# Query and conv projections in four column groups of 32 tokens instead of two of 64

**Trace summary.** One profiled execution on the slowest core, in us unless ns is written; L12 is line 12 of the kernel. 1 busy time (PEld: TensorE's weight loads), 2 busy tenths in 40 slices (PEclk: granted clock), 3 DMA queues, 4 the chain that ended last, 5 costly groups with the idle time before them and its releaser, 6 DMA issues.

```text
span 602.0 us, 7668 instructions; the slowest of 8 cores (599.0 to 602.0 us)
## 1 busy us (share of the span) xinstructions
PE 581.2 (97%) x3308; PEld 423.9 (70%) x3308; DVE 275.1 (46%) x350; ACT 171.7 (29%) x233; POOL 105.6 (18%) x64
## 2 busy tenths in 40 slices
PE   7799999999999999999999999999999999999994
PEld 6578888888888888888888887447677357544441
DVE  3847555345353454444434524874961433032213
ACT  5544222132122322222214212852124322222111
POOL 3599995000000000000000000005910000000000
PEclk8889999999999999999999999999999999999998
DMA  7995223232242322422213224695299999999992
GB/s 215 312 324 157 70 94 117 71 127 83 75 135 70 108 102 71 139 71 88 88 36 125 85 73 136 191 317 164 72 293 297 293 347 340 345 342 343 325 341 65
DMA packets 18164, 106.08 MB, mean 176 GB/s; under 512 B 2769, under 2 KB 3921, under 8 KB 6098
## 3 DMA queue, kind: packets, MB, share of 16 engines
q1 hardware_dynamic: 18128, 105.59, 54.1%
q10 hardware_dynamic: 2, 0.00, 0.0%
HBM read 105.32 MB, written 0.26 MB: 175 GB/s over the span
## 4 chain that ended last, share of the span: by engine, by line
PE 87%; DMA 7%; DVE 3%; issue 1%; ACT 0%; SPq 0%; DVEq 0%; ACTq 0%
PE bank L1205 23%; PE bank L1206 22%; PE bank L1207 22%; PE bank L1219 10%; PE bank L1213 7%; DMA w_raw<-in_weights 5%; PE bank L1256 3%; DMA hT<-in_xT 2%; DVE n_lo L833 1%; DVE w_lo L1177 1%; PE bank L1272 0%; PE bank L1278 0%; DVE o_r L829 0%; DVE h_own L914 0%; DVE mixed_mem L966 0%
## 5 line engine op out<-in xcount | busy, mean ns | idle before, releaser
L1205 PE MATMUL bank<-n_hi,w_hi 128*128 128x512 f32 x384 | 152.8, 398 | 6.2 <-DVE w_lo L1177 6.2
L1206 PE MATMUL bank<-n_lo,w_hi 128*128 128x512 f32 x384 | 151.5, 395 | 0.0
L1207 PE MATMUL bank<-n_hi,w_lo 128*128 128x512 f32 x384 | 151.1, 393 | 0.0
L817 DVE TENSOR_TENSOR w_lo<-w_raw,w_hi 128x2048 fp32r<-128x2048 f32 (+1 forms) x37 | 84.3, 2280 | 35.0 <-ACT w_hi L477 35.0
L1205 PEld LDWEIGHTS bank<-n_hi,w_hi 128*128 128x128 f32 x384 | 73.2, 191 | 25.1 <-issue 6.6
L477 ACT ACTIVATE w_hi<-w_raw 128x2048 fp32r<-128x2048 f32 (+1 forms) x37 | 68.7, 1859 | 71.9 <-PE bank L1207 66.5
L1207 PEld LDWEIGHTS bank<-n_hi,w_lo 128*128 128x128 f32 x384 | 73.3, 191 | 15.7
L1206 PEld LDWEIGHTS bank<-n_lo,w_hi 128*128 128x128 f32 x384 | 73.1, 190 | 15.3 <-issue 0.2
L1205 PE MATMUL bank<-h_hi,w_hi 128*128 128x512 f32 x176 | 68.6, 390 | 1.7 <-issue 1.7
L1207 PE MATMUL bank<-h_hi,w_lo 128*128 128x512 f32 x176 | 68.5, 389 | 0.0
L1206 PE MATMUL bank<-h_lo,w_hi 128*128 128x512 f32 x176 | 68.5, 389 | 0.0
(11 more groups left out here) (200 smaller groups left out, 570.3 us busy)
## 6 DMA issues: line engine op xcount, KB each, us to landing
w_raw<-in_weights SPq DMA_DIRECT2D x94, 1024.0 KB, 13.5
hT<-in_xT SPq DMA_DIRECT2D x4, 512.0 KB, 8.7
w_raw<-in_weights SPq DMA_DIRECT2D x4, 256.0 KB, 9.9
memT_raw<-in_memT SPq DMA_DIRECT2D x1, 1024.0 KB, 27.1
w_raw<-in_weights SPq DMA_DIRECT2D x2, 512.0 KB, 4.2
mem_raw<-in_mem SPq DMA_DIRECT2D x1, 1024.0 KB, 11.7
const<-in_constants SPq DMA_DIRECT2D x1, 352.5 KB, 15.4
out_yT<-y SPq DMA_DIRECT2D x1, 256.0 KB, 2.6
```

The lines of the kernel that those rows point to most:

```text
L817: dve.tensor_tensor(w_lo[s][:, 0:w], w_raw[s][:, 0:w], w_hi[HI_SLOT[n]][:, 0:w].bitcast(F32), ALU.subtract).then_inc(w_lo_dve, 1)
L1205: pe.matmul(dst, w[0], x[0], start=first, stop=False)
L1206: pe.matmul(dst, w[0], x[1], start=False, stop=False)
L1207: return pe.matmul(dst, w[1], x[0], start=False, stop=last)
```

**Timings so far.**

| | before |
|---|---|
| time, median of 3 (lowest to highest) | 604.51 us (603.78 to 645.03) |
| time of the profiled execution | 603.77 us |
| its span, slowest core | 602.0 us (all: 599.0 to 602.0) |
| PE busy | 581.2 us (97%) |
| DVE / ACT / POOL busy | 275.1 / 171.7 / 105.6 us |
| DMA moved | 106.08 MB |
| chain that ended last | PE 87%, DMA 7%, DVE 3% |
| six projection tiles (L1256) | first start 383.4 us, last start 403.4 us, 80 records |
| DMA share, 383.4 to 404 us | 0.91 |
| DMA share, 404 to 430 us | 0.43 |
| DMA share, 430 to 460 us | 0.83 |
| DMA share, 460 to 480 / 480 to 500 / 500 to 550 us | 0.96 / 1.01 / 1.00 |
| granted TensorE clock, 375 to 550 us | 1.00 |

**Computes.**

```python
def hybrid_mixer(n, cos, sin, w_in, ...):
    proj = n @ w_in                                  # (512, 1024) @ (1024, 2560)
    conv_in, q, k, v = jnp.split(proj, [1024, 1536, 2048], axis=-1)
    a, g = jnp.split(conv_in, 2, axis=-1)            # 512 columns each
    u = a * jax.nn.sigmoid(g)
    u = causal_depthwise_conv(u, conv_w, conv_b)     # width 31: 30 tokens of history
    u = jax.nn.silu(layer_norm(u, conv_ln_g, conv_ln_b))
    q = apply_rope(q.reshape(bsz, seq, 8, 64), cos, sin)
    ...
    o = differential_attention(q1, q2, k1, k2, v, lam)
    ...
    return jnp.concatenate([u, o], axis=-1) @ w_out

h = h + 0.5 * swiglu_ffn(rms_norm(h, ffn1_norm), ffn1_w_gu, ffn1_w_down)
h = h + hybrid_mixer(rms_norm(h, mix_norm), ...)
h = h + memory_cross_attention(rms_norm(h, xattn_norm), rms_norm(mem, mem_norm), ...)
h = h + 0.5 * swiglu_ffn(rms_norm(h, ffn2_norm), ffn2_w_gu, ffn2_w_down)
y = rms_norm(h, final_norm)
```

**Change tried.** Each projection matmul takes 32 tokens as stationary operand instead of 64. The convolution gets three column groups (96 tokens, in places 0 to 2 of banks 1 and 2); the two groups of the own tokens' queries both go to place 3, in banks 0 and 3, so that every chunk is summed in one place. The token sums move from bank 3 to bank 7 and get a fifth column for the conv tokens' order, the rows behind are cut to 96 or 64 partitions, and the queries are copied by two activations of 32 partitions instead of one of 128.

```diff
--- before.py
+++ after.py
@@ -55,6 +55,7 @@
 OWN = T // CORES
 OWN0 = T - OWN
 CW = OWN + HALO
+CONV_ROWS = 3 * P // 4
 
 
 GROUP = 4
@@ -305,7 +306,8 @@
         eps, lam_exp, sign = small[:, 0:1], small[:, 1:3], small[:, 3:4]
         da_gain, r_col = small[:, 4:5], small[:, 8:12]
         keep_r, table_in = small[:, 5:6], small[:, 6:7]
-        neg_max, row_sum, inverse, weight = small[:, 12:16], small[:, 16:20], small[:, 20:24], small[:, 24:28]
+        r_conv = small[0:CONV_ROWS, 12:13]
+        neg_max, row_sum, inverse, weight = small[:, 44:48], small[:, 16:20], small[:, 20:24], small[:, 24:28]
         mem_sq, mem_col = small[:, 28:30], small[:, 30:32]
         x_max, x_sum = small[:, 32:34], small[:, 34:36]
 
@@ -498,7 +500,7 @@
             def column_root(phase):
 
                 act.wait_ge(col_stat, phase + 1)
-                act.activation(r_col, bank[:, (4, 3)[phase], 0:TT], ACT.Sqrt, bias=eps, scale=1.0 / D).then_inc(col_std, 1)
+                act.activation(small[:, 8:12 + phase], bank[:, (4, 7)[phase], 0:TT + phase], ACT.Sqrt, bias=eps, scale=1.0 / D).then_inc(col_std, 1)
 
             def copy_rows(kind, b, n):
 
@@ -614,9 +616,11 @@
                         act.wait_ge(own_copied, 1)
                         act.wait_ge(xg_lo_done, 2 * DC)
                         act.wait_ge(w_used, n + 1)
-                        act.activation(q_rows[:, :], bank[:, 0, :], ACT.Copy, scale=SCALE).then_inc(q_copied, 1)
+                        for half, to in enumerate((0, 3)):
+                            act.activation(q_rows[half * 32:(half + 1) * 32, :], bank[3 * 32:P, to, :], ACT.Copy,
+                                           scale=SCALE).then_inc(q_copied, 1)
                         act.wait_ge(col_r, 2)
-                        act.activation(conv_g[:, :], bank[:, 1, :], ACT.Sigmoid, scale=r_col[:, TT - 1:TT]).then_inc(sig_done, 1)
+                        act.activation(conv_g[0:CONV_ROWS, :], bank[0:CONV_ROWS, 1, :], ACT.Sigmoid, scale=r_conv).then_inc(sig_done, 1)
                 elif kind == "k" and i == 0:
                     act.wait_ge(u_turned, 1)
                     act.activation(u_win[:, :, :], bank[:, 1, 0:CC * CW].rearrange("p (c t) -> p c t", c=CC),
@@ -837,7 +841,7 @@
             def token_norm(phase):
 
                 dve.wait_ge(col_std, phase + 1)
-                dve.reciprocal(r_col, r_col).then_inc(col_r, 1)
+                dve.reciprocal(small[:, 8:12 + phase], small[:, 8:12 + phase]).then_inc(col_r, 1)
                 dve.wait_ge(col_r, phase + 1)
                 dve.wait_ge(const_landed, 16)
                 dve.wait_ge(col_stat, phase + 1)
@@ -1035,22 +1039,23 @@
                 elif kind == "p":
                     if i == 3:
                         token_norm(1)
-                        dve.tensor_tensor(keep_r, r_col[:, TT - 1:TT], keep, ALU.mult).then_inc(table_done, 1)
+                        dve.tensor_tensor(keep_r[0:CONV_ROWS, :], r_conv, keep[0:CONV_ROWS, :], ALU.mult).then_inc(table_done, 1)
                     elif i == 4:
                         dve.wait_ge(r_spread, 2)
                         dve.wait_ge(trig_done, 2)
-                        dve.tensor_tensor(ang_c[:, :], ang_c[:, :], bank[:, 3, :], ALU.mult).then_inc(table_done, 1)
-                        dve.scalar_tensor_tensor(out=ang_s[:, :], in0=ang_s[:, :], scalar=rope_sign, in1=bank[:, 3, :],
+                        dve.tensor_tensor(ang_c[:, :], ang_c[:, :], bank[:, 7, :], ALU.mult).then_inc(table_done, 1)
+                        dve.scalar_tensor_tensor(out=ang_s[:, :], in0=ang_s[:, :], scalar=rope_sign, in1=bank[:, 7, :],
                                                  op0=ALU.mult, op1=ALU.mult).then_inc(table_done, 1)
                     elif i == 5:
-                        dve.wait_ge(q_copied, 1)
+                        dve.wait_ge(q_copied, 2)
                         rows_in, rows_out = [t.rearrange("p (s a d) -> p s a d", a=2, d=HD // 2)
-                                             for t in (q_rows[:, :], q_turn[:, :])]
+                                             for t in (q_rows[0:OWN, :], q_turn[0:OWN, :])]
                         for a in range(2):
                             dve.tensor_copy(rows_out[:, :, a, :], rows_in[:, :, 1 - a, :]).then_inc(q_permuted, 1)
                         dve.wait_ge(table_done, 3)
                         dve.wait_ge(sig_done, 1)
-                        dve.scalar_tensor_tensor(out=u_rows[:, :], in0=bank[:, 2, :], scalar=keep_r, in1=conv_g[:, :],
+                        dve.scalar_tensor_tensor(out=u_rows[0:CONV_ROWS, :], in0=bank[0:CONV_ROWS, 2, :],
+                                                 scalar=keep_r[0:CONV_ROWS, :], in1=conv_g[0:CONV_ROWS, :],
                                                  op0=ALU.mult, op1=ALU.mult).then_inc(u_done, 1)
                 elif kind == "k" and i == 0:
                     dve.wait_ge(q_turned, 1)
@@ -1244,17 +1249,18 @@
             def projected(n, m):
 
                 k, kind = PROJECTED[m]
+                w = own_cols(n, m % 4 * 4 * P, 4 * P)
+
+                def columns(to, place, group):
+                    return pe.matmul(bank[place * 32:(place + 1) * 32, to, :], own_n[:, k, group * 32:(group + 1) * 32], w,
+                                     start=k == 0, stop=k == DC - 1)
+
                 if kind == "q":
                     pe.wait_ge(own_n_done, k + 1)
-                    halves, to = (k % 2,), 0
-                else:
-                    halves, to = (1 - k % 2, k % 2), 1 if kind == "conv_g" else 2
-                for a in halves:
-                    first, last, tokens = k == 0, k == DC - 1, slice(a * OWN, (a + 1) * OWN)
-                    if kind == "q":
-                        first, last, tokens = k < 2, k >= DC - 2, slice(OWN, P)
-                    done = pe.matmul(bank[a * OWN:(a + 1) * OWN, to, :], own_n[:, k, tokens],
-                                     own_cols(n, m % 4 * 4 * P, 4 * P), start=first, stop=last)
+                    columns(0, 3, 2)
+                    return columns(3, 3, 3)
+                for place in range(3):
+                    done = columns(1 if kind == "conv_g" else 2, place, place + 1)
                 return done
 
             def sum_over_partitions(dst, chunks):
@@ -1270,6 +1276,11 @@
                     pe.wait_ge(mid_sums, DC - 1)
                 for t in range(TT):
                     last = pe.matmul(bank[:, to, t:t + 1], ss[:, t * P:(t + 1) * P], ones[:, 0:1], start=True, stop=True)
+                if phase:
+                    for place, group in enumerate((1, 2, 3, 0)):
+                        c0 = T - P + group * 32
+                        last = pe.matmul(bank[place * 32:(place + 1) * 32, to, TT:TT + 1], ss[:, c0:c0 + 32], ones[:, 0:1],
+                                         start=True, stop=True)
                 last.then_inc(col_stat, 1)
 
             def spread(phase, to):
@@ -1284,14 +1295,15 @@
                 for turn, t in enumerate((q_rows, q_turn)):
                     for h in range(HEADS):
                         c0 = turn * M + h * OWN
-                        last = in_halves(bank[:, 0, c0:c0 + OWN], t[:, h * P:(h + 1) * P], fold_1)
+                        last = in_halves(bank[:, 0, c0:c0 + OWN], t[0:OWN, h * P:(h + 1) * P], ident[0:OWN, 0:OWN])
                 last.then_inc(q_turned, 1)
 
             def turn_windows():
 
                 pe.wait_ge(u_done, 1)
                 for c in range(CC):
-                    last = in_halves(bank[:, 1, c * CW:(c + 1) * CW], u_rows[:, c * P:(c + 1) * P], ident[:, P - CW:P])
+                    last = in_halves(bank[:, 1, c * CW:(c + 1) * CW], u_rows[0:CONV_ROWS, c * P:(c + 1) * P],
+                                     ident[0:CONV_ROWS, CONV_ROWS - CW:CONV_ROWS])
                 last.then_inc(u_turned, 1)
 
             def scores(h):
@@ -1428,9 +1440,9 @@
                         last = projected(n, m)
                     last.then_inc(w_used, 1)
                     if i == 3:
-                        token_sums(1, 3)
+                        token_sums(1, 7)
                     elif i == 4:
-                        spread(1, 3)
+                        spread(1, 7)
                 elif kind == "k":
                     for j in range(2):
                         for k in range(DC):
@@ -1584,7 +1596,7 @@
     p = np.arange(P)
     token = (np.arange(T) + OWN * (core + 1)) % T
     mask = np.where(token[None, :] <= (OWN * core + p % OWN)[:, None], 0.0, NEG)
-    keep = np.where(OWN * (core + 1) - P + p >= 0, 1.0, 0.0)[:, None]
+    keep = np.where(OWN * (core + 1) - P + p + P // 4 >= 0, 1.0, 0.0)[:, None]
     fold = np.where((p % OWN)[:, None] == np.arange(OWN)[None, :], 1.0, 0.0)
     return np.concatenate([mask, keep, fold, np.eye(P)], axis=1).astype(np.float32)
```

**Effect.** About level: a run takes 0.33% less time than it did.

| | before | after |
|---|---|---|
| median | 604.51 us (11 runs) | 602.38 us (11 runs) |
| profiled execution, its time / span of its slowest core | 603.77 / 602.0 us | 603.15 / 601.4 us |
| projections, from their first matmul to the first key matmul | 20.50 us | 18.23 us |
| records of the projections | 80 | 128 |
| start of the projections to the end of the span, mean of 8 cores | 217.87 us | 215.52 us |

The ratio is 0.9967, 95% interval 0.9958 to 0.9977: the kernel is faster by 2.0 us (1.4 to 2.5). Disturbed executions, in which one die ran at a lower clock, are among the 11 and are left out of the ratio.

What follows compares the result with a forecast made beforehand. TensorE was taken to set the pace in the projections, weights the end. Three turns less save 2.6 us, small sums take back about 0.5, leaving 2.1; about 1.8 us reach the end: 602.7 us, 8 in 10 between 600.5 and 608.0.

Steps and rivals of the forecast that it cites:

- Turns instead of matmuls: Projections, six weight tiles: time follows uses of the busiest column group, 18 instead of 21 at about 0.86 us, 2.6 us less.
- Four at once: Projections on TensorE: four matmuls of 32 columns run at the same time, giving 12, 3 and 3 turns, 18 in all.
- two at once: Projections: the array feeds only two such matmuls whatever their width, 36 to 38 turns, about 618 us; over 2% slower: 0.11.
- The sums: Token sums between the projections: four more small ones take back at most 1.0 us, nearer 0.5 us.
- The spread: Spread of the norm comes at 398.1 instead of 399.35 us; its diagonal is there at 397.80 us, so no new wait.
- The query copies: Behind the projections: the two smaller copies of the queries fit ahead of the turning matmuls; no size given.
- Reaching the end: Weights set the end; their stream's start moves with TensorE, so about 1.8 us of the 2.1 us saved arrives there.

**Why the prediction was right.**

Forecast were 602.7 us (600.5 to 608.0), no change beyond 2%; measured were 602.38 us, 2.0 us (1.4 to 2.5) less than before. The mechanism that was forecast is the one that the runs show; the size of the small sums, the spare time ahead of the spread and the reading of the wait at the end were off.

- **Turns instead of matmuls.** A float32 matmul over 512 columns holds its place, the group of columns that it uses, for a turn of 0.86 us. The prediction counted how often the busiest place is used: 21 turns before, 18 after, 2.6 us less. This is the main cause of the measured gain. The changed kernel shows 10.42 us, 2.98 us and 2.71 us for its 12, 3 and 3 turns (the first four weight tiles, the fifth and the sixth), where 11.31, 3.58 and 3.58 us stood before, together 2.36 us less, or 2.59 us without a wait of 0.23 us. The rise from 40 to 64 matmuls cost nothing.
- **Four at once.** The prediction took this as the likeliest case without a row for it and named two at once as its rival, at 618 us. The trace of the kernel after shows four records in one window at full clock, and no slower turns. That it came out so is not something the rows before could have told. The rival's sum was also too high: two at a time in the order of the kernel, the 64 matmuls make 34 turns and not 36 to 38, by this count about 616 us. With the conv tokens as one matmul of 96 columns, beside which nothing ran, the stage took 31.29 us instead of 18.23 us and the kernel was 8.3 us slower than before (7.6 us on the cores with the higher clock). So the side-by-side run of equal groups is the cause, and not the cut of the tokens as such.
- **The sums.** Four more small sums were put at about 0.5 us; they lengthened the sums by 0.09 us (1.07 for 0.98 us). This term was sized too large.
- **The spread.** The prediction saw no new wait, with 0.3 us to spare between the diagonal, which VectorE builds, and TensorE. TensorE came earlier than put, as the sums were cheaper, and waited 0.23 us on the slowest core, 0.22 to 0.23 us on all. The diagonal came when it was put, 14.4 us behind the start of the projections in both kernels, since VectorE splits two weight tiles first. The two errors nearly cancel, by luck: forecast for the stage 2.1 us, measured 2.27 us.
- **The query copies.** They were expected to fit ahead of the matmuls that turn the queries. They did: those follow the first key matmul by 2.96 us, before by 2.95 us.
- **Reaching the end.** The prediction expected 1.8 us of the stage's 2.1 us at the end, since the weight stream that sets the end starts as TensorE frees buffers. Measured are 2.0 us (1.4 to 2.5) in the time, and 2.3 us from the start of the projections to the end, mean of 8 cores; from the first key matmul to the end it is 197.36 us before and 197.29 us after, so the stage is the whole of it. One reading in this step was wrong: the prediction says that TensorE waits 32.84 us for weights. That is the last weight transfer from issue to landing (32.57 us after); TensorE was idle for weights for 1.12 us of this time before and for 0.50 us after on the slowest core, and on some cores not at all. So TensorE and the weights arrive at the end nearly level, and the step held because both moved: the last transfer was issued 2.0 us and landed 2.3 us earlier behind the start of the projections (207.84 and 205.53 us, slowest cores). Nor was the stream unbroken from 430 us on: the DMA share was 0.83 up to 460 us and 1.00 only from about 480 us. A kernel with two turns (1.7 us) less in the sixth tile was 4.1 us (2.1 to 6.1) faster than before at a lower clock, at which no weight transfer stood in the chain at the end; that agrees but doesn't test the stream. That the stream moves is read from two profiles, not isolated by a run.

What the prediction left unsaid is how much hangs on the order and on equal widths. The same 64 matmuls, issued place by place inside each tile, need 14 + 5 + 5 turns and made the kernel 0.49% (0.26 to 0.71%) slower than before, against 0.33% faster as written (the two were timed at different granted clocks, 0.90 and 0.99, each beside the kernel before). With two of the three conv groups joined to one of 64 columns the stage took 41.75 us instead of 18.23 us.

**What to carry to other kernels.**

For float32 matmuls with few stationary columns, cut all of them to one width, give each accumulation a fixed place, and count turns of the busiest place in the order of issue, with room for one matmul waiting at each place (this fits the one order that was tried); the number of matmuls hardly mattered here. Don't mix widths in such a stretch, and interleave the places. Then look at what the next consumer waits for: here VectorE's diagonal is now 0.23 us behind TensorE and held up by VectorE's own splits of weights, so turns saved ahead of the spread should buy nothing more, and only those behind it would (no run tried the former). And a long transfer on the chain is not idle time of TensorE: look at the idle time itself.

**What the runs showed of the hardware that was not expected.**

- Column groups of different widths did not overlap even when their places were apart: 64 and 32 columns in turn gave 0.98 to 1.00 us for each matmul, where a turn among equals is 0.86 us.
- A matmul can start ahead of an earlier one whose place is busy: with the same matmuls issued place by place, 1, 2, 3, 3, 2 of them ran at a time in the last tile, 5 turns where strict order needs 8.
- Four more sums with 32 stationary columns and one moving column took 0.24 us as a stretch and delayed what followed by 0.09 us, where the four with 128 columns took 0.98 us. The small ones also lie in four different places; whether their width or their running side by side makes them cheap is not separated.
